# Experts read column slices of a token table laid out once per round, in place of a gather product per pair

## What was changed

At the start of a round VectorE works out, from the places and the counts, the first row of each expert in a table ordered by expert (`starts_i`) and the two rows of each token (`at1`, `at2`). GpSimd writes every token's row (4 KB) to the two places of the table `xrows` in HBM, by six indirect stores of 128 rows. TensorE makes the first 128 rows directly with a one-hot product (`first_rows`), so that pair 0 can start its up product; the other five tiles of rows are read back by ScalarE's queue and transposed by TensorE (`other_rows`) behind that. All land in `Xr`, features on partitions and table rows along the free axis. For every pair GpSimd then reads each expert's start into a register and copies 64 columns of `Xr` from there to `Xg`. The gather product, its two bank copies and the per-pair `Sel` are gone; `Wsel` is built from the places directly.

The order within a pair changes as well: w3 (bank B) before w1, six chunks of the scatter, the transpose of `hid`, the last two chunks, the transpose of the weights, and the second half of the down product before the first. The weight loads follow this order, w2's now wait for the whole down product, and four instead of three tiles are preloaded for the next round. `xrows` is filled with zeros in the mixer stage (twelve stores of 256 KB). The buffers' places in the arena move, and the final stage keeps two vectors elsewhere. The diff is cut: lines that are only taken away are left out where the listing above has them.

```diff
+TOP_K = 2
+ROWS = T * TOP_K
+ROW_TILES = ROWS // P
+NOWHERE = 4096.0
...
+        left = sb("left", N_EXP)
         rounds_i = sb("rounds_i", 1, I32)
+        starts_i = sb("starts_i", N_EXP, I32)
+        rows_i = sb("rows_i", TOP_K * TILES, I32)
...
+        xrows = nc.dram_tensor("xrows", [ROWS, D], F32).ap()
...
+        unit = [arena[:, m_at + i * 4096:m_at + (i + 1) * 4096] for i in range(6)]
+        assert m_at + 6 * 4096 <= AR_N
...
+        XW = ROWS + SLOTS
+        Xr = moe(KC * XW).rearrange("p (c r) -> p c r", c=KC)
+        Xs = [moe(D) for _ in range(2)]
+        Xg = moe(KC * P).rearrange("p (c j s) -> p c j s", c=KC, j=2)
+        Sel = moe(TILES * P).rearrange("p (t r) -> p t r", t=TILES)
         Wsel = moe(TILES * P).rearrange("p (t j s) -> p t j s", t=TILES, j=2)
...
+                    sp.wait_ge(sem("blank_ready"), 1)
+                    for t in range(ROW_TILES):
+                        for half in range(2):
+                            sp.dma_start(xrows[t * P:(t + 1) * P, half * 512:(half + 1) * 512], blank)\
+                              .then_inc(sem("rows_cleared"), 16)
...
                     sp.wait_ge(sem("mix_ready"), 2)
-                    for j in range(2):
-                        sp.dma_start(unit[j], a["exp_w1"][bass.ds((layer * N_EXP + j) * P, P), :])\
-                          .then_inc(sem("first_loaded"), 16)
-                    pr.filled(sp, f"out1_{KC - 1}")
-                    sp.dma_start(unit[2], a["exp_w3"][bass.ds(layer * N_EXP * P, P), :])\
-                      .then_inc(sem("first_loaded"), 16)
+                    for m, name in ((1, "exp_w3"), (0, "exp_w1")):
+                        for j in range(2):
+                            sp.dma_start(unit[2 * m + j], a[name][bass.ds((layer * N_EXP + j) * P, P), :])\
+                              .then_inc(sem("first_loaded"), 16)
...
+                    L.step(v.tensor_copy(left[:, :], b[:, T:T + N_EXP]), hold=False)
...
+                    for j in range(2):
+                        load(0, 2, j)
                     with sp.Fori(1, PAIRS) as i:
+                        full_b(sp, i - 1, B_UP)
+                        for j in range(2):
+                            load(i, 1, j)
+                        full_a(sp, i - 1, A_UP)
+                        for j in range(2):
+                            load(i, 0, j)
+                        full_a(sp, i - 1, A_DOWN)
+                        for j in range(2):
+                            load(i, 2, j)
+                    full_b(sp, LAST, B_UP)
+                    for j in range(2):
+                        load(0, 1, j)
                     full_a(sp, LAST, A_UP)
                     for j in range(2):
                         load(0, 0, j)
+                    for u in range(4):
...
                         sp.wait_ge(sem(f"unit{u}"), 16 * PAIRS)
                 @block.tensor
                 def _(pe):
                     mm = nc.tensor.matmul
+                    def first_rows():
+                        pe.wait_ge(sem("sel_ready"), 1)
+                        for half, (b, name) in enumerate(((bA, "xd_a_filled"), (bB, "xd_b_filled"))):
+                            for c in range(4):
+                                for t in range(TILES):
+                                    last = mm(b[:, c * P:(c + 1) * P], h2tok[:, t, (4 * half + c) * P:(4 * half + c + 1) * P],
+                                              Sel[:, t, :], start=(t == 0), stop=(t == TILES - 1))
+                            last.then_inc(sem(name), 1)
+                    def other_rows():
+                        emptied_a(pe, 0, A_UP)
+                        emptied_b(pe, 0, B_UP)
+                        for t in range(1, ROW_TILES):
+                            pe.wait_ge(sem(f"rows_loaded{t % 2}"), 16 * ((t + 1) // 2))
+                            for half, (b, full, done) in enumerate(((bA, "xd_a_filled", "xd_a_emptied"),
+                                                                    (bB, "xd_b_filled", "xd_b_emptied"))):
+                                pe.wait_ge(sem(done), t)
+                                for c in range(4):
+                                    last = nc.tensor.transpose(b[:, c * P:(c + 1) * P],
+                                                               Xs[t % 2][:, (4 * half + c) * P:(4 * half + c + 1) * P], ident)
+                                last.then_inc(sem(full), 1)
+                        pe.wait_ge(sem("xd_a_emptied"), ROW_TILES)
+                        pe.wait_ge(sem("xd_b_emptied"), ROW_TILES)
                     def loaded(i, m, j):
+                        if m == 2:
                             pe.wait_ge(sem(f"unit{2 * m + j}"), i * 16 + 16)
                         elif not (isinstance(i, int) and i == 0):
                             pe.wait_ge(sem(f"unit{2 * m + j}"), i * 16)
                     def up(i):
+                        pe.wait_ge(sem("xg_ready"), i * 2 + 2)
+                        for m, b in ((1, bB), (0, bA)):
+                            if isinstance(i, int) and i == 0:
+                                pe.wait_ge(sem("xd_b_emptied" if m else "xd_a_emptied"), 1)
+                            elif m:
+                                emptied_b(pe, i - 1, B_DOWN)
+                            else:
+                                emptied_a(pe, i - 1, A_DOWN)
                             for j in range(2):
                                 loaded(i, m, j)
                             for c in range(KC):
                                 for j in range(2):
                                     last = mm(b[HALF[j], :], Xg[:, c, j, :], unit[2 * m + j][:, c * DE:(c + 1) * DE],
                                               start=(c == 0), stop=(c == KC - 1))
                             last.then_inc(sem("b_filled" if m else "a_filled"), 1)
+                    def scatter(chunks):
+                        for c in chunks:
                             for bk, col, t0, n in segments(c):
                                 mm(bank[bk][:, col:col + n], yg[:, c * P:(c + 1) * P], WselT[:, t0:t0 + n],
                                    start=False, stop=True, skip_group_check=True)
+                    def turn_hidden(i):
+                        emptied_b(pe, i, B_UP)
                         for f_ in range(FC):
+                            last = nc.tensor.transpose(bB[:, f_ * P:(f_ + 1) * P], hid[:, f_ * P:(f_ + 1) * P], ident)
+                        last.then_inc(sem("b_filled"), 1)
+                    def turn_weights(i):
                         pe.wait_ge(sem("wsel_ready"), i + 1)
                         emptied_a(pe, i, A_UP)
                         for t in range(TILES):
                             last = nc.tensor.transpose(bA[:, t * P:(t + 1) * P], Wsel[:, t, :, :].rearrange(js), ident)
                         last.then_inc(sem("a_filled"), 1)
+                    def down(i):
                         for j in range(2):
                             loaded(i, 2, j)
                         emptied_b(pe, i, B_HT)
+                        for half, b in ((1, bB), (0, bA)):
+                            if not half:
+                                emptied_a(pe, i, A_WT)
+                            for f_ in range(FC):
+                                for j in range(2):
+                                    lo = f_ * D + half * 512
+                                    last = mm(b[HALF[j], :], hidT[:, f_, j, :], unit[4 + j][:, lo:lo + 512],
+                                              start=(f_ == 0), stop=(f_ == FC - 1))
+                            last.then_inc(sem("b_filled" if half else "a_filled"), 1)
+                    def pair(i):
+                        up(i)
+                        scatter(range(6))
+                        turn_hidden(i)
+                        scatter(range(6, KC))
+                        turn_weights(i)
+                        down(i)
+                    first_rows()
                     up(0)
+                    other_rows()
+                    turn_hidden(0)
+                    turn_weights(0)
+                    down(0)
+                    pairs(pe, pair)
+                    emptied_a(pe, LAST, A_DOWN)
                     emptied_b(pe, LAST, B_DOWN)
+                    scatter(range(KC))
                 @block.vector
                 def _(dve):
+                    L = Lane(dve, "front_steps")
                     v = nc.vector
+                    tt, ts, stt = v.tensor_tensor, v.tensor_scalar, v.scalar_tensor_tensor
+                    count, upto, start = here
+                    L.step(ts(now, pos3, float(SLOTS), None, ALU.is_lt), hold=False)
+                    L.step(ts(count, left[:, :], float(SLOTS), 0.0, ALU.min, ALU.max))
+                    L.step(stt(now, pos3, 0.0, now, ALU.is_ge, ALU.mult), hold=False)
+                    L.step(v.tensor_tensor_scan(upto, ck("ones", N_EXP), count, 0.0, ALU.mult, ALU.add))
```

(131 more changed lines are left out.)

71 lines of the change are left out of this document (10 added, 61 removed).

## What the kernel has to compute

```python
def hier_moe(h, rg_w, rg_b, re_w, re_b, w1, w3, w2):
    ...
    e_top, e_loc = lax.top_k(e_prob, TOP_K)
    weights = g_top * e_top / jnp.sum(e_top, axis=-1, keepdims=True)
    idx = g_idx * EXP_PER_GROUP + e_loc
    y = grouped_expert_mlp(hf, idx, weights.astype(hf.dtype), w1, w3, w2)
    ...
# grouped_expert_mlp, for each block of tokens of one expert e:
        hid = jax.nn.silu(x_blk @ w1[e]) * (x_blk @ w3[e])
        return hid @ w2[e]
# w1, w3: 1024 x 512 and w2: 512 x 1024 of each expert, float32
# the result is weighted and added back to the token's row
```

## The kernel as it stood

| what | value |
|---|---|
| time, median of 3 runs | 2188.59 us |
| span of the profiled execution | 2184.8 us |
| TensorE matmul busy | 1905.4 us (87%) |
| VectorE, ScalarE, GpSimd busy | 617.1, 364.0, 125.5 us |
| DMA moved, mean rate | 506.35 MB, 232 GB/s |
| gather product busy, matmul line 1561 | 190.6 us (two records for each matmul) |
| up, down, scatter product busy, lines 1583, 1598, 1590 | 447.1, 226.8, 174.9 us |

### Profiler output for the unedited kernel

How to read it: one execution, slowest core, us unless ns; L and a number is a source line. 1 busy time by engine, 2 the same in 40 slices (tenths; PEclk the granted TensorE clock), 3 DMA queues, 4 the chain that set the end, 5 groups by cost and what they waited for, 6 DMA issues and landing times. The chain is left out here.

```text
span 2184.8 us, 30834 instructions
## 1 busy us (share of the span) xinstructions
PE 1905.4 (87%) x12586; PEld 1103.6 (51%) x12586; DVE 617.1 (28%) x1531; ACT 364.0 (17%) x749; POOL 125.5 (6%) x200
## 2 busy tenths in 40 slices
PE   6998777987999999999689986778889999999994
PEld 3555555655454544544345555566545454454442
DVE  3034567452101111010122436754510101101012
ACT  1111333121110101010021123331311010101101
POOL 0002022200000000000000112112000000000000
PEclk8999889997999999999899998999889999999997
DMA  8551000034998898989576310001389889898982
GB/s 320 213 199 47 15 1 2 30 141 180 400 379 349 354 376 355 376 346 379 219 283 231 135 49 1 1 16 35 120 344 387 354 354 376 353 377 344 375 355 97
DMA packets 43729, 506.35 MB, mean 232 GB/s; under 512 B 5104, under 2 KB 7152, under 8 KB 8688
## 3 DMA queue, kind: packets, MB, share of 16 engines
q1 hardware_dynamic: 41472, 502.98, 57.1%
q10 hardware_dynamic: 2160, 2.03, 0.3%
HBM read 502.90 MB, written 2.10 MB: 231 GB/s over the span
## 5 line engine op out<-in xcount | busy, mean ns | idle before, releaser
L1583 PE MATMUL bank<-arena 128*64 128x512 f32 x2048 | 447.1, 594 | 0.0
L1583 PEld LDWEIGHTS bank<-arena 128*64 128x64 f32 x2048 | 141.3, 136 | 281.4 <-issue 277.5
L1598 PE MATMUL bank<-arena 128*64 128x512 f32 x1024 | 226.8, 594 | 22.5 <-ACT arena L1694 20.8
L478 PE MATMUL bank<-arena 128*128 128x385 f32 x704 | 242.6, 502 | 4.2 <-ACT arena L914 4.2
L1561 PE MATMUL bank<-arena 128*128 128x128 f32 x1536 | 190.6, 282 | 45.3 <-DVE arena L1678 23.8
L1561 PEld LDWEIGHTS bank<-arena 128*128 128x128 f32 x1536 | 179.1, 194 | 78.6 <-DVE arena L1678 50.2
L478 PEld LDWEIGHTS bank<-arena 128*128 128x128 f32 x704 | 135.4, 196 | 96.7 <-issue 12.1
L1590 PE MATMUL bank<-arena 128*128 128x384 f32 (+2 forms) x768 | 174.9, 384 | 1.8 <-DVE arena L1678 1.8
L875 POOL TENSOR_TENSOR arena<-arena,const 128x256 f32<-128x256 f32 x168 | 123.4, 759 | 699.0 <-DVE arena L1219 565.3
L1590 PEld LDWEIGHTS bank<-arena 128*128 128x128 f32 x768 | 123.3, 190 | 59.8 <-issue 27.8
L1598 PEld LDWEIGHTS bank<-arena 128*64 128x64 f32 x1024 | 71.8, 135 | 155.6 <-issue 128.8
(11 more groups left out here) (250 smaller groups left out, 1805.1 us busy)
## 6 DMA issues: line engine op xcount, KB each, us to landing
arena<-in_exp_w SPq DMA_DIRECT2D x198, 2048.0 KB, 12.3
arena<-in_w_mod SPq DMA_DIRECT2D x48, 1024.0 KB, 5.8
arena<-in_w_in SPq DMA_DIRECT2D x22, 1024.0 KB, 8.3
arena<-in_w_out SPq DMA_DIRECT2D x8, 768.0 KB, 4.2
const<-in_const SPq DMA_DIRECT2D x1, 2213.5 KB, 10.9
arena<-in_w_rest SPq DMA_DIRECT2D x2, 1024.0 KB, 4.8
x_sb<-in_xT SPq DMA_DIRECT2D x1, 1536.0 KB, 6.2
out_yT<-arena SPq DMA_DIRECT2D x1, 1536.0 KB, 5.1
```

The source lines that it names most:

```text
L478: last = mm(b[:, 0:W - 2], w[:, c, j * P:(j + 1) * P], hT[:, c, 1:W - 1], start=(c == 0), stop=(c == KC - 1))
L1583: last = mm(b[HALF[j], :], Xg[:, c, j, :], unit[2 * m + j][:, c * DE:(c + 1) * DE], start=(c == 0), stop=(c == KC - 1))
L1598: last = mm(b[HALF[j], :], hidT[:, f_, j, :], unit[4 + j][:, lo:lo + 512], start=(f_ == 0), stop=(f_ == FC - 1))
```

## A guess before measuring

TensorE sets the pace before the change, the weight transfers after it, at a period near 30 us. Two layers each gain 66 us and pay 18 us: 96 us less, so 2092 us, range 2052 to 2130.

## On the chip

Run time went down by 4.1%.

The changed kernel took 2098.64 us (median of 4 runs, 2096.43 to 2099.57) against 2188.72 us; the ratio is 0.9585, 95% interval [0.9573, 0.9596], 90 us less. Its profiled execution spans 2094.7 us, 90.1 us less than the 2184.8 us of before.

The account below looks back on a forecast made before the run.

Parts of the forecast that it names:

- The new limit is the weight queue: Steady expert pairs: TensorE stops being the limit; 12.6 MB of weights at 425 to 431 GB/s take 29.2 to 29.6 us.
- What TensorE would be left with: Steady pair: without two 2.94 us gather halves and their waits, some 7.3 us leave TensorE, about 27.4 us remain.
- The steady gain: Steady pairs: period near 30 us, 4.7 us less, on about 14 of a layer's 16 pairs, 66 us a layer.
- The start of the round: Slower from VectorE operations, stores and rows read back (13 us), stream idle 10 us more; 18 us a layer with round's end.
- The round's end: One more preloaded unit must land at the end of the round; included in the 18 us a layer.
- GpSimd's slice copies at no price: Each pair: GpSimd's two slice copies hide behind the down product and the scatter, priced at nothing.
- The order: Within a pair: freeing w3, w1, w2 leaves several us of slack before each load, so a period near 30 us.
- The strongest way to the other side: Weight queue stays at 359 GB/s, period near 35 us, start costs 20 us a layer: about 2230 us; slower overall 0.06.

## Review

### Why the prediction was right, and where its terms were off

The main cause of the 90 us: the gather product per pair kept TensorE at 34.73 us a pair in a stage whose weight transfers need only 29.4 us. Without it the transfers set the pace. The kernel before with nothing but the gather products of pairs 1 to 15 and their bank copies left out took 2030.4 us and ran its steady pairs in 29.4 us, the same period as the changed kernel's 29.41 us (before: 34.73 us), with the DMA engines at a share of 1.01 and 429 GB/s. Over 14 periods and two layers the changed kernel saves 148.9 us (74.6 + 74.3). It gives some 59 us of that back, 57 us of it at the start of the two rounds.

- **The new limit is the weight queue.** The prediction took the rate from one full stretch (431 GB/s) and 12.6 MB a pair, and got 29.2 to 29.6 us, rounded up to 30. Right: 29.41 us on the mean of 14 periods, at 427 to 428 GB/s. With five of six weight tiles loaded, the period fell to 26.95 us, the DMA share to 0.94, and TensorE was busy without a gap (100.00 of 100 us). So it was the bytes that held the pairs. The Trainium skill, page "DMA: Bandwidth & Descriptors", section "Where 436 GB/s comes from", gives 16 SBUF ports that carry 435 GB/s together, and calls them the bottleneck. The trace fits under that: 427 GB/s from 590 to 1020 us. That section of the Trainium skill says too that for transfers between HBM and SBUF the HBM side binds, at about 358 GB/s; here the measurement differs, and decides. The section of the Trainium skill ahead of it on that page, "Measured (HBM→SBUF, 128 partitions, SWDGE, issued from GpSimd)", ties about 358 GB/s to both cores of the HBM domain streaming; this program runs on one core, and no run here shows that case.
- **What TensorE would be left with.** Forecast 27.4 us, by subtracting the gather halves and their waits. With five of six tiles loaded, so that it waits for no weights, a pair took 26.95 us in the changed kernel; in the kernel before without its gather, the one period of a round without a wait for weights took 27.86 us, and in it TensorE still waited 0.88 us for VectorE's bank copy ahead of the down product. That wait is gone in the new order (no row of the changed kernel's steady pairs has it), which accounts for the 0.9 us between the two.
- **The steady gain.** Forecast 66 us a layer (14 periods shorter by 4.7 us), measured 74.6 and 74.3. Off because the period was rounded up to 30 us.
- **The start of the round.** Forecast 18 us a layer with the round's end. Measured 26.7 us in the first layer: 10.9 us up to the point where the first pair's up products are multiplied into `hid`, and 15.8 us from there to the same point of the second pair. In the second layer it was 30.5 us (14.5 and 16.0); 2.6 us of the 14.5 passed before the round's first operation, and no run shows why. This is the term that was mis-sized. The prediction named 13 us for the rows' 5.8 MB, 10 us more of idle stream and one more tile at the end, the first two of which already add up to 23 us; no working leads from them to 18. The trace has the 5.77 MB, and from 520 to 590 us a DMA share of 0.75 against 0.95 before, which is 14 us more of idle stream and not 10.
- **What the start is made of.** With the table's trip through HBM left out (no stores of rows, no read back, the transposes kept) the kernel took 2065.2 us, 33.4 us less by the medians and 30 us by the ratios, so the trip is 15 to 17 us a layer, mostly waiting for rows: from the end of the first up product to the transposes of that pair's `hid` it took 9.2 us in place of 23.1 us. The reads of rows shared the DMA engines there with the second pair's weight tiles, and landed 10.1 us after their issue; whether they would have come sooner ahead of those tiles was not tested. While TensorE waits, the second pair's w2 can't be loaded, and the queue runs dry, at 9 GB/s for 10 us. The 10.9 us ahead of it are read from the trace: VectorE's chain of small operations (5.1 us to the first product, 0.75 us before), the first product (8.15 us, 7.05 us before), the wait for the first slice copies (3.66 us), and the first up product at a clock of 0.89 (15.67 us, at 1.00 before 13.97 us).
- **The round's end.** The fourth preloaded tile was counted as a cost; the end is 0.2 and 0.7 us longer.
- **GpSimd's slice copies at no price.** Right in the steady part, where they end 11 us before their reader starts; wrong for the first pair of a round, where nothing hides them: there they took 1.7 us of the 3.66 us that TensorE waited (534.18 to 535.86 us).
- **The order.** The prediction leaned on the new order of freeing for the slack before each load. It wasn't needed: with the old order of products and loads put back, the changed kernel took 2097.2 us, ratio to before 0.9586 for 0.9585, and the period from pair 3 to pair 14 was 29.48 us in both.
- **The strongest way to the other side**, a queue that can't hold its rate for a whole round, did not come. The DMA share was 1.00 or 1.01 from 590 us to 1020 us of the span, in the first layer, and 1.01 on the mean from 1620 us to 2040 us in the second.

The mechanism was as forecast, a new limit set by the weight bytes. That the total came so close was in part luck: the two misses, 8 us a layer too little gained and 9 to 14 us too little paid, nearly cancel, 2092 us forecast and 2098.6 us measured.

### What to carry to other kernels

When one engine is the limit and the transfers run at a share of 0.88, taking work off that engine pays only down to the period that the bytes allow at the full rate, and that period can be worked out ahead from a stretch in which the queue is full. Of 7.8 us a pair taken off TensorE (34.73 to 26.95), 5.3 us became time. A stall long enough to leave the full stream with nothing to load is not made up later: the 13.9 us that left the start of each round with the trip through HBM all came off the time (27.8 us of some 30 to 33). So a kernel that becomes bound by its stream should do the one-time preparation of a round where the stream still has free buffers; that this would win back those microseconds here is argued from that run, and no run tried it. A reordering that was made to give loads slack is to be tested alone before it is credited.

### What the hardware showed beyond that

The granted clock dropped in the steady part although TensorE was busy for 94.14 of 100 us. Stretches of the changed kernel (bounds, length, busy us of PE, PEld, DVE, ACT, POOL, granted clock, DMA share, GB/s), and two more of its waits on w1:

```profile
813.00:820.00 7.00, 7.00 (x36) 2.29 (x33) 0.00 (x0) 0.60 (x1) 0.00 (x0) 1.00 0.99 419
820.00:823.00 3.00, 0.77 (x4) 0.00 (x0) 0.00 (x0) 0.00 (x0) 0.00 (x0) 1.00 1.02 431
823.00:831.00 8.00, 7.93 (x30) 2.81 (x32) 0.00 (x0) 0.00 (x0) 0.00 (x0) 0.79 1.01 428
831.00:841.00 10.00, 10.00 (x51) 5.74 (x49) 1.38 (x2) 1.09 (x2) 1.23 (x2) 1.00 1.01 429
```

```profile
734.64 7.10 PE L1612 MATMUL bank<-arena 128*64 128x512 f32 x32 [2.30 <-DMA arena<-in_exp_w]
...
764.12 8.79 PE L1612 MATMUL bank<-arena 128*64 128x512 f32 x32 [2.32 <-DMA arena<-in_exp_w]
```

After the wait of 2.30 us the mean clock was 0.79 over the next 8 us (between the levels of 1.2 and 2.4 GHz, so part of the stretch at each), and the product took 8.73 us in place of 7.10. The wait alone does not decide it: of 18 waits of 2.16 to 2.32 us in the two rounds, 10 were followed by a product of 8.7 to 8.8 us and 8 by one of 7.10 us, as the two rows show. After a slow product the next wait was 0.6 to 0.7 us, because the product used up the rest of it. With the old order of products and loads the waits were at most 1.58 us, the clock from 620 to 980 us stayed at 1.00 and each such product took 7.10 us. The time was the same (2097.2 and 2098.6 us): in a stage that the transfers bound, the slower products only used up the wait.
